# Expert rows in units of 64, two units per step in the column halves of TensorE

### What is the reference?

```python
D_MODEL, N_EXPERTS, N_EXPERT_GROUPS, TOP_K, D_EXPERT = 1024, 32, 4, 2, 512
...
aff = jax.nn.sigmoid((xf @ router_w).astype(jnp.float32))
...
# grp: the group with the best two scores; loc: the two best experts in it
e_idx = (grp[:, None] * EXPERTS_PER_GROUP + loc).astype(jnp.int32)
...
def expert_block(args):
    tok, e = args
    gt, up = jnp.split(x_pad[tok] @ w_in[e], 2, axis=-1)      # w_in[e] 1024 x 1024
    return (jax.nn.silu(gt) * up) @ w_out[e]                  # w_out[e] 512 x 1024
...
y = jnp.zeros((n + 1, D), jnp.float32).at[slot_tok].add(y_slots)[:n]
```

### What was edited?

`phase_post` cuts the rows of each expert into units of 64 (at least one per expert) and writes two tables: for each unit the slot of its expert's weights and how many experts must be loaded, and for each expert the number of units up to its end. `phase_moe` takes two units per step, one in columns 0 to 63 of the stationary operand and one in columns 64 to 127; each product is issued once per half. The first unit's product reads its weights in place, at a slot number read into a register. The second unit's weights are copied by VectorE (even parts) and ScalarE (odd parts) into `lane`, a ring of 6 of the 12 parts. `wi` and `wo` have three slots, and every expert's weights are loaded once, in order, by SyncE; GpSimd counts them as loaded for the others, and ScalarE issues the X loads.

```diff
+UNIT, NU, RING, LANE = 64, 64, 3, 6
...
-                link(dve.tensor_tensor(ta[:], oh[:], rkb, ALU.mult))
+                wide16 = lambda x: x.rearrange("p (e o) -> p e o", o=1).broadcast_to([P, NE, 16])
+                link(dve.tensor_copy(cnt[:], ps_lg[:]))
+                link(dve.tensor_tensor(cmp_[:], wide16(cnt[:]), th[:, 0:16].rearrange("p (o j) -> p o j", o=1).broadcast_to([P, NE, 16]), ALU.is_gt))
+                link(dve.tensor_reduce(nu[:], cmp_[:], AX, ALU.add))
+                link(dve.tensor_scalar(nu[:], nu[:], 1.0, None, ALU.add))
+                link(dve.tensor_tensor_scan(incl[:], ones[:, 0:NE], nu[:], 0.0, ALU.mult, ALU.add))
+                link(dve.tensor_tensor(ub[:], incl[:], nu[:], ALU.subtract))
+                ubb = ub[:].rearrange("p (o e) -> p o e", o=1).broadcast_to([P, TT, NE])
+                link(dve.scalar_tensor_tensor(out=sel[:], in0=ubb, scalar=float(UNIT), in1=ps_rk, op0=ALU.mult, op1=ALU.add))
+                link(dve.tensor_tensor(ta[:], oh[:], sel[:].rearrange("p t (o e) -> p t o e", o=1).broadcast_to([P, TT, 2, NE]), ALU.mult))
                 link(dve.tensor_reduce(RK[:], flat(ta[:]), AX, ALU.add))
...
-                for jj in range(8):
-                    link(dve.tensor_scalar(cmp_[:, jj, 0:TT * 2], RK[:], 128.0 * (jj + 1), None, ALU.is_ge))
...
+                dve.tensor_copy(tixi[:], tixf[:]).then_inc(s_tix, 1)
...
-        wi = A.sb("wi", [P, 2, KC, 2 * DE])
-        wo = A.sb("wo", [P, 2, KE, D])
+        wi = A.sb("wi", [P, RING, KC, 2 * DE])
+        wo = A.sb("wo", [P, RING, KE, D])
+        lane = A.sb("lane", [P, LANE, 2, 512])
...
+        def part(q, slot):
+
+            src, m = (wi, q) if q < 8 else (wo, q - 8)
+            half, k = (m // 4, 2 * (m % 4)) if q < 8 else (m // 2, 2 * (m % 2))
+            return src[:, ds(slot, 1), k:k + 2, half * 512:(half + 1) * 512].rearrange("p o k n -> p (o k) n")
+
+        def slot_of(eng, u):
+
+            return eng.value_load(units[0:1, ds(u * 2, 1)], min_val=0, max_val=RING - 1)
+
+        def ready_of(eng, u):
+
+            return eng.value_load(units[0:1, ds(u * 2 + 1, 1)], min_val=1, max_val=NE)
+
+        def bodies(eng):
+
+            eng.wait_ge(s_k, 48)
+            return eng.value_load(tab[0:1, 0:1], min_val=NE // 4, max_val=NU // 4)
+
+        def past(eng, e):
+
+            return eng.value_load(tab[0:1, 1 + e:2 + e], min_val=1, max_val=NU)
...
+                def w_out(e):
+
+                    if e >= RING:
+                        sp.wait_ge(s_outd, past(sp, e - RING) + 2)
+                    sp.dma_start(wo[:, e % RING], W_OUT[e].rearrange("(k p) n -> p k n", p=P)).then_inc(s_wo[e % RING], 16)
+
+                for e in range(NE):
+                    if e == RING:
+                        sp.wait_ge(s_k, 48)
+                    if e >= RING:
+                        sp.wait_ge(s_ind, past(sp, e - RING))
+                    sp.dma_start(wi[:, e % RING], W_IN[e].rearrange("(k p) n -> p k n", p=P)).then_inc(s_wi[e % RING], 16)
+                    if e:
+                        w_out(e - 1)
+                w_out(NE - 1)
...
+                for e in range(NE + 1):
+                    if e < NE:
+                        pool.wait_ge(s_wi[e % RING], 16 * (e // RING + 1))
+                        pool.sem_inc(s_in, 1)
+                    if e:
+                        pool.wait_ge(s_wo[(e - 1) % RING], 16 * ((e - 1) // RING + 1))
+                        pool.sem_inc(s_out, 1)
...
+                def pair(out, lhsT, q, slot, start, stop):
+
+                    src, m = (wi, q) if q < 8 else (wo, q - 8)
+                    half, k0 = (m // 4, 2 * (m % 4)) if q < 8 else (m // 2, 2 * (m % 2))
+                    for i in range(2):
+                        k = k0 + i
+                        rhs = src[:, ds(slot, 1), k, half * 512:(half + 1) * 512].rearrange("p o n -> p (o n)")
+                        pe.matmul(out[column(0), half], lhsT[:, k, column(0)], rhs, start=start and i == 0, stop=stop and i == 1)
+                        ins = pe.matmul(out[column(1), half], lhsT[:, k, column(1)], lane[:, q % LANE, i],
+                                        start=start and i == 0, stop=stop and i == 1)
                     return ins
 
...
+                pe.wait_ge(s_c0, LANE)
                 with pe.Fori(0, n) as i:
+                    old, old_ready = slot_of(pe, i * 4), ready_of(pe, i * 4 + 1)
                     for j in range(2):
-
-                        if j:
-                            dv_.wait(pe, "xT0", i, apart=s_nil)
-                        else:
-                            dv_.wait_before(pe, "xT1", i, apart=s_nil)
+                        now, now_ready = slot_of(pe, i * 4 + (2 * j + 2)), ready_of(pe, i * 4 + (2 * j + 3))
+                        ac_was = lambda n: (ac_.wait if j else ac_.wait_before)(pe, f"{n}_{1 - j}", i, apart=s_nil)
+                        dv_was = lambda n: (dv_.wait if j else dv_.wait_before)(pe, f"{n}_{1 - j}", i, apart=s_nil)
+
+                        def copied(q):
+
+                            eng_, was = (ac_, ac_was) if q % 2 else (dv_, dv_was)
+                            if q < LANE:
+                                was(f"n{q}")
+                            else:
+                                eng_.wait(pe, f"c{q}_{j}", i, apart=s_nil)
+
+                        dv_was("xT")
+                        if j == 0:
                             pe.wait_ge(s_x0, 2)
-                        pe.wait_ge(s_wi[j], i * 16 + 16)
-                        for half, name in enumerate(("gate", "up")):
-                            (ac_.wait if j else ac_.wait_before)(pe, f"silu{1 - j}", i, apart=s_nil)
-                            if half:
-                                (dv_.wait if j else dv_.wait_before)(pe, f"h{1 - j}", i, apart=s_nil)
-                            for k in range(KC):
-                                ins = pe.matmul(ps_h[:, half], xT[:, j, k, :], wi[:, j, k, half * DE:(half + 1) * DE],
-                                                start=(k == 0), stop=(k == KC - 1))
-                            pe_.step(f"{name}{j}", ins)
+                        pe.wait_ge(s_in, now_ready)
+                        for q in range(8):
+                            if q == 0:
+                                ac_was("silu")
+                            if q == 4:
+                                dv_was("h")
+                            copied(q)
+                            pe_.step(f"{used[q]}_{j}", pair(ps_h, xT[:, j], q, now, q % 4 == 0, q % 4 == 3))
 
                         pe.wait_ge(s_x[1 - j], i * 16 + 16 + 16 * j)
-                        pe_.step(f"xT{j}", transposes(1 - j))
-
-                        if j:
-                            ac_.wait(pe, "hT0", i, apart=s_nil)
-                        else:
+                        pe_.step(f"xT_{j}", transposes(1 - j, s_ind))
+
+                        if j == 0:
                             pe.wait_ge(s_z, 1)
-                            ac_.wait_before(pe, "hT1", i, apart=s_nil)
-                        pe.wait_ge(s_wo[1 - j], i * 16 + 16)
-                        for half in range(2):
-                            if half:
-                                (dv_.wait if j else dv_.wait_before)(pe, f"y1{1 - j}", i, apart=s_nil)
-                            else:
-                                (ac_.wait if j else ac_.wait_before)(pe, f"y0{1 - j}", i, apart=s_nil)
-                            for k in range(KE):
-                                ins = pe.matmul(ps_y[:, half], hT[:, k, :], wo[:, 1 - j, k, half * 512:(half + 1) * 512],
-                                                start=(k == 0), stop=(k == KE - 1))
-                            pe_.step(f"y{half}{j}", ins)
-                        dv_.wait(pe, f"h{j}", i, apart=s_nil)
+                        ac_was("hT")
+                        pe.wait_ge(s_out, old_ready)
+                        for q in range(8, 12):
+                            if q == 8:
+                                ac_was("y0")
+                            if q == 10:
+                                dv_was("y1")
+                            copied(q)
+                            pe_.step(f"{used[q]}_{j}", pair(ps_y, hT, q, old, q % 2 == 0, q % 2 == 1))
+                        dv_.wait(pe, f"h_{j}", i, apart=s_nil)
                         for k in range(KE):
                             ins = pe.transpose(ps_a[:, k * P:(k + 1) * P], h[:, k * P:(k + 1) * P], ident[:])
-                        pe_.step(f"hT{j}", ins)
-
-                ac_.wait(pe, "hT1", n - 1, apart=s_nil)
-                dv_.wait(pe, "y11", n - 1, apart=s_nil)
-                wait_at(pe, s_wo[1], n * 16 + 16, s_nil)
-                for half in range(2):
-                    for k in range(KE):
-                        ins = pe.matmul(ps_y[:, half], hT[:, k, :], wo[:, 1, k, half * 512:(half + 1) * 512],
-                                        start=(k == 0), stop=(k == KE - 1))
```

(108 more changed lines are left out.)

146 lines of the change are left out of this document (65 added, 81 removed).

### Where does the old version spend its time?

How to read it: one execution, slowest core, us unless ns; L and a number is a source line. 1 busy time by engine, 2 the same in 40 slices (tenths; PEclk the granted TensorE clock), 3 DMA queues, 4 the chain that set the end, 5 groups by cost and what they waited for, 6 DMA issues and landing times. The chain is left out here.

```text
span 4619.5 us, 62772 instructions
## 1 busy us (share of the span) xinstructions
PE 3725.0 (81%) x25816; PEld 2209.5 (48%) x25816; DVE 1465.2 (32%) x2905; ACT 745.4 (16%) x1306; POOL 668.0 (14%) x459
## 2 busy tenths in 40 slices
PE   5399985889976839999992589985895929999991
PEld 1166643788863414444441344544783514444440
DVE  0301102676766631111115421003565731111116
ACT  0000012223212201111112000113561201111102
POOL 0000003232231210000004000002242320000004
PEclk9699977999987869999996699997897959999995
DMA  9952122112116268888885421117625248888874
GB/s 400 363 217 82 60 89 97 63 36 68 39 34 202 77 231 338 328 339 337 331 322 191 137 76 59 64 54 156 155 73 180 87 159 335 333 332 337 339 291 182
DMA packets 346642, 877.17 MB, mean 190 GB/s; under 512 B 69157, under 2 KB 154165, under 8 KB 340686
## 3 DMA queue, kind: packets, MB, share of 16 engines
q1 hardware_dynamic: 293376, 675.89, 41.9%
q0 software_dynamic: 39648, 151.87, 8.2%
q10 hardware_dynamic: 13392, 46.13, 2.5%
HBM read 694.76 MB, written 183.29 MB: 190 GB/s over the span
## 5 line engine op out<-in xcount | busy, mean ns | idle before, releaser
L1885 PE MATMUL moe_ps_h<-moe_wi,moe_xT 128*128 128x512 f32 x2112 | 922.0, 595 | 18.6 <-DMA moe_wi<-in_moe_w_in_dram 18.6
L1885 PEld LDWEIGHTS moe_ps_h<-moe_wi,moe_xT 128*128 128x128 f32 x2112 | 398.7, 191 | 494.8 <-issue 494.8
L1904 PE MATMUL moe_ps_y<-moe_wo,moe_hT 128*128 128x512 f32 x1056 | 464.2, 593 | 0.0
L2349 PE MATMUL qkv_ps<-qkv_hh,qkv_wr 128*128 128x512 f32 (+1 forms) x1152 | 385.3, 492 | 22.1 <-DVE qkv_qsT L2299 19.6
L394 PE MATMUL mix_ps<-mix_mix,mix_wr 128*128 128x344 f32 x1152 | 336.0, 455 | 22.0 <-issue 22.0
L1962 DVE TENSOR_TENSOR moe_h<-moe_sg,moe_ps_h 128x512 f32<-128x512 f32 x66 | 45.4, 688 | 914.1 <-PE moe_ps_h L1885 914.1
L1904 PEld LDWEIGHTS moe_ps_y<-moe_wo,moe_hT 128*128 128x128 f32 x1056 | 195.9, 191 | 220.6 <-issue 220.6
L2349 PEld LDWEIGHTS qkv_ps<-qkv_hh,qkv_wr 128*128 128x128 f32 x1152 | 194.4, 196 | 213.2 <-issue 190.2
L394 PEld LDWEIGHTS mix_ps<-mix_mix,mix_wr 128*128 128x128 f32 x1152 | 220.7, 192 | 136.8 <-issue 24.2
L1727 PE MATMUL post_ps_mm<-post_wo,post_zt 128*128 128x512 f32 x576 | 275.5, 636 | 0.0
L1855 POOL DMA_DIRECT2D moe_X<-t_xs_d x66 | 34.8, 528 | 1394.0 <-PE moe_ps_x L1866 1377.2
(11 more groups left out here) (381 smaller groups left out, 4974.8 us busy)
## 6 DMA issues: line engine op xcount, KB each, us to landing
moe_wi<-in_moe_w_in_dram SPq DMA_DIRECT2D x66, 4096.0 KB, 16.1
moe_wo<-in_moe_w_out_dram SPq DMA_DIRECT2D x66, 2048.0 KB, 13.5
ada_w<-in_ada_w_dram SPq DMA_DIRECT2D x32, 1536.0 KB, 37.0
moe_X<-t_xs_d POOLq DMA_DIRECT2D x70, 512.0 KB
t_ysl_d<-moe_y ACTq DMA_DIRECT2D x68, 512.0 KB, 8.0
t_xs_d<-mix_z POOLq DMA_DIRECT2D x1, 25600.0 KB
t_proj_d<-mix_ev POOLq DMA_DIRECT2D x48, 516.0 KB
wkv_raw<-t_proj_d SPq DMA_DIRECT2D x40, 516.0 KB
```

What stands on the lines that cost most here:

```text
L1885: ins = pe.matmul(ps_h[:, half], xT[:, j, k, :], wi[:, j, k, half * DE:(half + 1) * DE], start=(k == 0), stop=(k == KC - 1))
L1904: ins = pe.matmul(ps_y[:, half], hT[:, k, :], wo[:, 1 - j, k, half * 512:(half + 1) * 512], start=(k == 0), stop=(k == KE - 1))
L2349: ins = pe.matmul(ps[n % 2][:, s, 0:w], wr[:, n % 4, k, :], hh[:, 0, k, s * 512:s * 512 + w], start=(k == 0), stop=(k == KC - 1))
```

### How long did it take before?

| what | value |
|---|---|
| time, median of 3 | 4616.48 us (4613.24 to 4618.18) |
| profiled execution, its own time | 4621.16 us |
| its span in the trace | 4619.5 us |
| PE / DVE / ACT / POOL busy | 81% / 32% / 16% / 14% |
| moe_wi loads | x66, 4096.0 KB each |
| moe_wo loads | x66, 2048.0 KB each |
| moe_X loads and t_ysl_d stores | x70 and x68, 512.0 KB each |
| moved in the slices of the first moe stage | 338, 328, 339, 337, 331, 322 GB/s |

### What was expected?

TensorE and transfers were both taken to bind the expert stage before. Two layers of -50 (steps), +11 (start) and -9 (routing) gave -96 us, with evening out by the ring about -135: 4480 us, range 4380 to 4600.

### Did it help?

The kernel now needs 3.6% less time.

The changed kernel took 4451.73 us (4446.44 to 4453.84, 4 runs), beside 4617.33 us of the kernel before in the same comparison: 165.6 us less, a ratio of 0.9639 (95% interval 0.9622 to 0.9656). Its profiled execution has a span of 4451.3 us.

What follows compares the result with a forecast made beforehand.

Steps and rivals of the forecast that it cites:

- the halves run side by side: Expert stage on TensorE: both column halves work at once, as 32-column matmuls do, so a step takes near one old block, 21.7 us.
- 25 steps a layer of 24 us: Expert stage: some 48 units a layer make 25 steps, 540 us of TensorE, plus 2 us a step for slot numbers and waits.
- the guess of 2 us a step: Expert stage: PE reading slot numbers and waiting for every copied part adds, as a guess, 2 us to each step.
- the copies hide: Expert stage: 12 copies of 128x1024 a step, six per engine at 1.2 us each, hide in the step's 22 us.
- an expert of one unit is bound by its transfer, 18 us: Expert stage: one-unit experts wait on 6.8 MB, 18 us; two-unit ones on TensorE, 24 us; 666 us a layer, 50 less.
- 380 GB/s: Expert stage: transfer rate taken as 333/0.87, at which about 228 MB a layer takes 600 us.
- the evening out by the ring of three slots: Expert stage: a ring of three partly evens out transfer-bound and TensorE-bound experts, moving the sum from -96 to about -135 us.
- start +11 us, routing -9 us: Per layer: first step may need two experts' input weights, +11 us; routing reaches the scatter in perhaps 6 us, not 15, -9.
- The feared other side: Expert stage: waits for copied parts stretch a step to 30 us, 750 us a layer, 4690 us; slower given 0.13.

### Why was the prediction right, and which of its steps were not?

**The main cause.** The kernel became 166 us faster because one step of TensorE now serves two units of 64 rows: 46 steps that take 22.5 to 22.9 us when nothing is late, in place of 66 blocks of 21.9 us. That is (66 x 21.9) - (46 x 22.7) = 401 us less work on TensorE. The two column halves do work at the same time: their passes start within 0.01 us of each other, and 96 passes of 0.43 us, 41 us in turn, fit in a step of under 23. The Trainium skill, "TensorEngine Tiling (Array Packing)", Key Properties, says that different tiles can load weights and multiply in parallel. This trace agrees, with both halves' passes starting together every 0.43 us.

**Where the other 235 us went.** Into late weights, for the most part. The 14 late steps took 216 us more than 22.7 us each: 184 us in which TensorE waits for copied parts, and some 30 us of passes at the lower clock behind these waits. The two stage starts took 12 us more in all, the two stage ends 11 us more, and the phases outside the expert stages 4 us less. Two things make the late steps. The first is the order of issue. SyncE sends all weights in one order, output weights of expert e-1 behind input weights of e. An output slot comes free only at a step's end, 8 us after the input slots, so the input load of the next step stood behind it though its slot was free (issued at 2162.08, free since 2152.69), and the queues ran dry meanwhile (53 GB/s from 2200 to 2206 us). With the output weights issued one place later the kernel took 4373.5 us, 78 less. SyncE's wait at output loads fell from 302 to 60 us in the first layer's steady part, and its wait for the slots of input loads rose from 158 to 318. The second is bytes: with half of the input weights' bytes left out, the first expert stage fell from 677 to 644 us, and with both edits to 614. Of the 87 us that late steps cost this stage, the edits gave back 34 each and 70 together. The last 17 us, and the second layer's share of bytes, weren't taken apart.

**Step: the halves run side by side.** Forecast from 32-column matmuls of the modulation stage, twelve passes in 1.91 us. Right, for 64 columns too, and also with two matmuls of one half in a row ahead of two of the other (4446.7 us, no change; a step 0.1 us longer).

**Step: 25 steps a layer of 24 us.** There were 24 and 22, at 22.7 us on average where nothing was late: the guess of 2 us a step for slot numbers and waits was 1.2 too high. TensorE's part of a layer was some 520 us and not 600. The old block was 21.9 us and not 21.7 (23 blocks in 500 us had been counted whole), which makes the 66 blocks 13 us longer in all than forecast. Of the 0.8 us above the old block, about 0.5 stands where full-width transposes meet half-width products: a step's output product starts 1.02 us after the transposes where it took 0.88, the next input product 0.59 after the last ones where it took 0.43, and the transposes start 0.53 us after the last pass in place of 0.43. The Trainium skill, "TensorEngine Tiling (Array Packing)", Key Properties, says that a change of the tiling mode drains TensorE. These gaps agree with it, and no run here takes the changes away. About 0.2 us more is the 0.4 us of every second step, most of which went when the copies were left out (22.6 us in place of 22.9).

**Step: the copies hide.** Right, but for the end of a stage. With nearly all of them left out the first expert stage was 5 us shorter, all of it at its end, where the last output product had waited 5.5 us for copies. The waits that the trace puts down to copied parts (184 us in both layers) stood against the announcement of landed weights instead (157 us in that kernel, whose second layer is routed otherwise). A copy was 0.69 us on VectorE and 1.05 on ScalarE, not the 1.2 that I took from a copy out of PSUM.

**Step: an expert of one unit is bound by its transfer, 18 us.** The mechanism was named wrongly and the size was too low. A late step that used up the weights of two experts took 44 us, 22 each: 22.5 us of TensorE, 19 us of waiting, and 2.6 us more for passes at the lower clock behind it (six pairs 0.86 us apart in place of 0.43, granted clock 0.50). Transfers were busy only 0.83 of these steps. After the order was mended a step took 33.7 us, 17 per expert: only then did the predicted bound hold. A rate can bound only what is issued early enough. The forecast also charged every expert of one unit with its transfer and took off 39 us for the evening out by the ring of three slots, a guess without working. The ring did more: only 14 of 46 steps were late.

**Step: 380 GB/s.** A fair rate for a whole layer, not a bound: the steady part ran at 377 to 380 GB/s with the mended order, and late steps at 405. The Trainium skill, "HBM Reference", Specifications (TRN2), says that a core streaming alone measures well above its share of about 358 GB/s, at about 425. These rates lie above that share, and agree so far; the late steps' 405 GB/s stayed below the 425.

**Step: start +11 us, routing -9 us.** The first product came 24.5 us after the stage's first load where it took 18.4, so +6, and much the same in the second layer. From the product that ranks the rows to the scatter it was 6.1 us in place of 14.9: right, and in the second layer the phase with routing fell from 301.9 to 294.0 us. In the first it was given back, in this pair of traces, and one cause is a line I had not priced: the fill of the expert output with zeros begins 16 blocks earlier and moves 8.4 MB more during mixing. With that line alone the kernel before took 0.37% more (0.24 to 0.49), with 11 us of new waits of TensorE for evacuated projections. How much of the first layer's 9 us it took in the changed kernel isn't shown to the microsecond, as traces with the same code up to there differ by 12 us.

**The sum.** Forecast -135, measured -166 (-168 between the two traces). By parts, forecast and then traces, both layers: the steps -139 and -187, the starts +22 and +12, the ends of the stages 0 and +11, the phases outside -18 and -4. Of the 48 us by which the steps were off, 13 are the length of the old block. The others are what is left of two errors of opposite sign, too much for TensorE (25 x 24 a layer in place of 23 x 22.7) and too little for an expert in a late step (18 us in place of 22). So the mechanism was right where it decides, in the halves side by side. That the number came within 31 us owes something to luck: the 39 us taken off for the ring were a guess, and without them the sum stood at -96. The feared other side, steps of 30 us from the waits for copies, didn't come; with start and end a step did take 677/24 = 28 and 675/22 = 31 us on average, but for late weights.

### What carries over to other kernels?

When one queue serves two kinds of buffer in order, each load waits for every slot ahead of it: order the loads by when their slots come free, and look at what a blocked issuer waits for before blaming bandwidth. A wait on a copy is the end of a chain; follow it to what the copy waited for, and take one link away to see whether the time moves or goes. Halving a block's rows paid on TensorE here because the halves share the array; what the stage then met were its weights, whose bytes are the same for half-filled blocks.

### What did the runs show of the hardware?

- Column halves overlap without alternating in the program: with two matmuls of one half and then two of the other, passes of both halves still started 0.05 us apart, every 0.43 us.
- A fill of 8.4 MB more ahead of the projections' stores on the same queue cost TensorE 11 us of waits, and ScalarE waited 37.2 us for its stores where it waited 15.2.
- After a wait of 19 us the next six pairs of passes took 1.06 to 1.11 us each in place of 0.59, at a granted clock of 0.50: this late load cost 2.6 us more than its wait.
- Matmuls of 64 columns next to transposes of 128 started 0.10 to 0.16 us later at each change between the two than products of 128 columns did, about 0.5 us in a step.
